# Adding the outputs of the last two experts to the tokens by TensorE from on-chip memory, and reading the other experts' rows earlier

## The chip, the cores and the metric

The kernel runs on one core of a Trainium2 chip. The metric is the device time of one launch in microseconds (us), median of the runs. TensorE is called PE here, its weight loads PEld, VectorE DVE, ScalarE ACT, GpSimd POOL and SyncE SP, as in the profile.

## The reference

One layer of a decoder: RMSNorm, a combined projection, three gated branches, a residual, and then a mixture of 32 experts (4 groups of 8). There are 576 tokens (512 of a prompt, 64 new ones) of 1024 float32 values. Each token picks one group and in it two experts, with weights that are computed from the router's logits. What matters here is the end:

```python
for gi in range(N_GROUPS):
    h = silu(einsum('nd,edf->nef', xt, e_wg[gi])) * einsum('nd,edf->nef', xt, e_wu[gi])
    out = out + einsum('nef,efd->nd', h * comb[:, gi, :, None], e_wd[gi])
h = h + out          # then the final RMSNorm with gain final_g
```

An expert has three weight matrices of 2 MB each (e_wg, e_wu: 1024 x 512; e_wd: 512 x 1024).

## The kernel before

**Routing.** After the branches, DVE ranks the logits and finds for every token its two experts, its place in each expert's list (slot12), and its two weights (c12). PE builds the lists of rows by small products (places at L724 and L726, lists at L734), with products nobody reads in between (`idle_products`, L620). An expert takes up to 64 tokens; if one had more, branches at the end (`general_...`) would work in rounds. They test `some_overflow`, a value read from on-chip memory, and do nothing with this input.

**Experts.** For e = 0 to 31: POOL gathers the expert's rows of the normed tokens from DRAM into xg (two buffers, two halves of a row on partitions 0 to 63 and 64 to 127, L975); PE turns them (`turn_in`, L741), DVE puts them into xs (L901); PE multiplies with gate and up weights (`gate_up`, L625 and L626, in two halves of the contraction, steps "gh" and "gu"); ACT applies silu (L803), DVE multiplies (L919), PE turns the result (`turn_h`, L768), DVE copies it (L929), PE multiplies with the down weights (`down`, L632), DVE copies the block to yo (L924), and POOL scatters its rows into a DRAM tensor, expert_outputs (L984). On PE the order is gate_up(e), turn_in(e+1), down(e-1), turn_h(e). Where two products write different halves of the output's partitions they are issued one after the other and their records overlap.

**Weights.** SP loads them, one DMA of 1 MB for each half matrix (L576), into nine slots of 2 MB, so three experts are in flight. `load(e, n)` loads matrix n of expert e. Loads of experts 0 and 1 and of matrix 0 of expert 2 are issued ahead of the routing's end; `load(2, 1)` waits for the logits; `load(2, 2)` goes into the slot over the routing's tiles and waits for c12 and for the first two gathers to have landed (L592). From expert 3 on, each load waits for the product that frees its slot. All of these loads lie in the one queue of SP.

**End.** When all scatters have landed, SP reads expert_outputs back (L609): for each of five token tiles (four of 128 tokens, one of 64) and each of the two choices one DMA, into yb. DVE adds both with their weights to h (L945, L947: step "sum"), ACT takes the mean square and the root (L813, L815: "sq", "root"), DVE inverts and scales (L937, L939: `final`), SP stores the tile (L613, L615). `final(t-1)` is issued behind sum(t).

Of the kernel before, what the change touches and what calls it, by code (L numbers as in the profile page):

```python
# [26 lines left out]
F32 = mybir.dt.float32  # L27
# [130 lines left out]
def build(nc, x_prompt, x_sample, state_rwkv_S, state_rwkv_shift, cache_mem_k, cache_mem_v, mem_prompt,  # L158
# [6 lines left out]
    with ctx:  # L165
# [40 lines left out]
        ones = sb("ones", [128, 128])  # L206
        before = sb("before", [128, 128])
        same_head = sb("same_head", [128, 128])
        head_mean = sb("head_mean", [128, 128])
# [176 lines left out]
        yo = [sb(f"yo{n}", [128, 512], F32, z3 + 51200 + 2048 * n) for n in range(2)]  # L386

        cu = z + 18432
        tab = route_tile("tab", [128, SPAN, EX], I32)
# [18 lines left out]
        fgb = sb("fgb", [128, D], F32, xnh_at + 32768)  # L408
        yb = [slots[0][:, 0:2048], slots[0][:, 2048:4096], slots[1][:, 0:2048], slots[1][:, 2048:4096], slots[2][:, 0:2048]]
        sqx = sb("sqx", [128, D], F32, z3 + 20480 + 8192)  # L410
# [74 lines left out]
        def before_in_lane(c):  # L485
# [66 lines left out]
        dve_o = Steps(sem("dve_o"), ["wr"] + [x for c in range(OUTS) for x in [("h", c, t) for t in range(5)] + ([("lg", c)] if c < OUTS - 1 else [])])  # L552
        pe_t = Steps(sem("pe_t"), ["pos", "lists"])
        act_t = Steps(sem("act_t"), ["root"] + [("x2", t) for t in range(5)] + ["exp_g", "exp_e"])
        dve_t = Steps(sem("dve_t"), ["clear", "sumsq", "ms", "rstd", "lg", "dg", "sel", "places", "rows", "lists", "addr", "de", "c12"])
        dve_l = Steps(sem("dve_l"), ["even", "gather0", "scatter0", "gather", "scatter"])
# [7 lines left out]
                                     + ([("ht", e)] if e < EX else [])])  # L564
        act_f = Steps(sem("act_f"), [x for t in range(5) for x in (("sq", t), ("root", t))])
        dve_f = Steps(sem("dve_f"), ["clear", ("sum", 0)] + [x for t in range(1, 5) for x in (("sum", t), ("inverse", t - 1), ("y", t - 1))]
                      + [("inverse", 4), ("y", 4)])
# [3 lines left out]
        def moe_sp(sp):  # L571
# [144 lines left out]
        def moe_pe(pe):  # L716
# [18 lines left out]
            pe_t.done(mm, "lists")  # L735
            idle_products(pe, 7, 28)

# [16 lines left out]
            def down(e):  # L754
                dve_e.wait(pe, ("ht", e))
                if e >= 2:
                    dve_e.wait(pe, ("y", e - 2))
                for f in range(2):
                    pe.wait_ge(eslot_loaded[(3 * e + 2) % NSLOT][f], 16 * ((3 * e + 2) // NSLOT + 1))
                    mm = expert_out(pe, psum[4 + e % 2], ht[e % 2], slots[(3 * e + 2) % NSLOT], range(2 * f, 2 * f + 2))  # L760
                pe_m.done(mm, ("d", e))

            def turn_h(e):
# [5 lines left out]
                pe_m.done(mm, ("ht", e))  # L769

            turn_in(0)
            for e in range(EX + 1):
                if e < EX:
                    gate_up(e)
                if e + 1 < EX:
                    dve_e.wait(pe, ("xs", e))
                    turn_in(e + 1)
                if e:
                    down(e - 1)
                if e < EX:  # L780
                    turn_h(e)
            general_pe(pe)

        def moe_act(act, seq):
# [11 lines left out]
            dve_t.wait(act, "de")  # L796
            act_t.done(act.activation(pg[:, 3, :], pg[:, 3, :], ACT.Exp), "exp_e")

            for e in range(EX):
# [5 lines left out]

            dve_f.wait(act, "clear")
            act.activation(rstd[:, 5:6], rstd[:, 6:7], ACT.Sqrt)

            for t, (_, tn) in enumerate(TILES):
                dve_f.wait(act, ("sum", t))  # L810
                if t >= 1:
                    act_f.wait(act, ("sq", t - 1))
                act_f.done(act.activation(sqx[0:tn, :], h[0:tn, t, :], ACT.Square, accum_out=ssq[0:tn, t:t + 1]), ("sq", t))  # L813
                act_f.wait(act, ("sq", t))
                act_f.done(act.activation(rstd[0:tn, t:t + 1], ssq[0:tn, t:t + 1], ACT.Sqrt, bias=rstd[0:tn, 6:7], scale=1.0 / D),  # L815
                           ("root", t))

        def moe_dve(dve, seq):
# [78 lines left out]
            seq(dve.tensor_tensor(c12[:, 0, :], pg[:, 1, :], pg[:, 5, :], ALU.mult))  # L897
            dve_t.done(dve.tensor_tensor(c12[:, 1, :], c12[:, 0, :], pg[:, 3, :], ALU.mult), "c12")

            def normed(to):  # L900
# [33 lines left out]
            def final(t):  # L934
# [5 lines left out]
                                                    ALU.mult, ALU.mult), ("y", t))  # L940

            dve.wait_ge(fg_loaded, 16)
# [56 lines left out]
        def general_sp(sp):  # L999

            pe_m.wait(sp, ("d", EX - 1))
            with sp.If(some_overflow(sp)):
                sp.wait_ge(listed, 160)
                for p in (0, 64):
# [9 lines left out]
        def general_pe(pe):  # L1014
            with pe.If(some_overflow(pe)):
                with pe.Fori(0, EX) as e:
                    with pe.Fori(0, MORE) as j:
                        r = MORE * e + j
                        await_round(pe, more_gathered, 16 * r + 16)
                        for c in range(4):  # L1020
                            mm = pe.transpose(psum[2][:, 128 * c:128 * c + 128], xg[0][:, c:512:4], ident[:, :])
# [3 lines left out]
                        pe_n.done(expert_in(pe, psum[0], xs[0], slots[0], slots[1]), "gu")  # L1025
                        dve_n.wait(pe, "h", r)
# [3 lines left out]
                        act_n.wait(pe, "ht", r)  # L1030
                        pe_n.done(expert_out(pe, psum[4], ht[0], slots[2]), "y")

        def general_act(act):
            dve_e.wait(act, ("h", EX - 1))
            with act.If(some_overflow(act)):
                with act.Fori(0, EX) as e:
                    with act.Fori(0, MORE) as j:
                        r = MORE * e + j
                        pe_n.wait(act, "gu", r)
                        act_n.done(act.activation(sg[:, :], psum[0][64:128, :], ACT.Silu), "silu")  # L1040
                        pe_n.wait(act, "ht", r)
                        act_n.done(act.activation(ht[0][:, :, :], psum[3][:, 0:256].rearrange("p (f n) -> p f n", n=CAP), ACT.Copy), "ht")

        def general_dve(dve):
            with dve.If(some_overflow(dve)):
# [8 lines left out]
                with dve.Fori(0, EX) as e:  # L1054
                    with dve.Fori(0, MORE) as j:
                        r = MORE * e + j
                        pe_n.wait(dve, "t", r)
                        dve_n.done(dve.tensor_tensor(xs[0][:, :, :].rearrange("p c (f n) -> p c f n", n=CAP),
                                                     psum[2][:, :].rearrange("p (c f n) -> p c f n", c=4, n=CAP),
                                                     g2x[:, :, :].rearrange("p f c -> p c f").unsqueeze(3).to_broadcast([128, 4, 2, CAP]), ALU.mult), "xs")  # L1060
                        act_n.wait(dve, "silu", r)
                        dve_n.done(dve.tensor_tensor(h2[:, :], sg[:, :], psum[0][0:64, :], ALU.mult), "h")
                        pe_n.wait(dve, "y", r)
                        dve_n.done(dve.tensor_copy(yo[0][:, :], psum[4][:, :]), "y")

        def general_pool(pool, seq):

            for n in range(2):
                pool.wait_ge(scattered[n], 16 * (EX // 2))
            dve_t.wait(pool, "addr")  # L1070
            pool.wait_ge(far_stored, 16)
            with pool.If(some_overflow(pool)):
# [5 lines left out]
                with pool.Fori(0, EX) as e:  # L1078
                    with pool.Fori(0, MORE) as j:
# [7 lines left out]
                        dve_n.wait(pool, "y", r)  # L1087
                        pool.indirect_dma_start(y_rows, bass.IndirectOffsetOnAxis(is_[:, 0:1], 0), yo[0][:, :], None,
                                                bounds_check=4 * NT - 1, oob_is_err=False).then_inc(more_scattered, 16)
# [1767 lines left out]
```

## Time and profile before

| | |
|---|---|
| median of 3 runs | 1322.78 us (1320.04 to 1323.03) |
| profiled execution, its own time | 1323.27 us |
| its span, first to last instruction | 1321.5 us |
| PE busy | 1184.7 us (90%) |
| DVE busy | 423.4 us (32%) |
| ACT busy | 310.3 us (23%) |
| weights of the experts | 64 DMAs of 1 MB for each of e_wg, e_wu, e_wd |
| read from HBM, written | 273.44 MB, 15.60 MB |

Times inside the execution are us from the start of its span; 1.8 us of its time lie outside. A share of busy time is a mean over stages with different limits: which resource sets the end has to be read stage by stage.

### The profile page before, as it was taken

How to read it: one execution, taken by the hardware profiler on the slowest of the kernel's cores; microseconds unless marked ns; L12 is line 12 of the kernel's file. 1: busy time of each engine (PE TensorE's matmuls, PEld its weight loads, DVE VectorE, ACT ScalarE, POOL GpSimd, SP SyncE). 2: the span in 40 equal slices, each digit the busy share in tenths (PEclk: the TensorE clock that was granted, in tenths of full speed). 3: DMA queues.
4: the chain of work that ended last, by engine and by line, in shares of the span. 5: the costliest groups of instructions: out<-in, count | busy, mean ns of one | idle time of the engine just before them, and what ended most of it. 6: DMA issues, size and time to landing. Idle time of an engine off the chain costs nothing. (4 is left out here: it accounts for less than half of the span.)

```text
span 1321.5 us, 23698 instructions
## 1 busy us (share of the span) xinstructions
PE 1184.7 (90%) x10532; PEld 874.2 (66%) x10532; DVE 423.4 (32%) x731; ACT 310.3 (23%) x518; POOL 93.3 (7%) x132
## 2 busy tenths in 40 slices
PE   6999998999999999999999997999877888878870
PEld 5899898987889879999999785333322333323330
DVE  4347622333345534333334223122111111111116
ACT  5454322332432534322223321000000000000002
POOL 2000000000100010000000000111111111111100
PEclk9989999998999999999999999999999899999995
DMA  7210105000322662232323758999999999999976
GB/s 234 65 32 1 34 6 162 4 3 6 105 87 68 194 195 72 78 91 73 96 73 123 285 197 309 408 419 418 419 420 420 419 420 419 420 420 419 419 322 219
DMA packets 113424, 283.27 MB, mean 214 GB/s; under 512 B 23779, under 2 KB 71093, under 8 KB 88746
## 3 DMA queue, kind: packets, MB, share of 16 engines
q1 hardware_dynamic: 107546, 269.93, 54.2%
q0 software_dynamic: 5120, 9.46, 1.9%
q10 hardware_dynamic: 656, 2.36, 0.4%
q8 instruction: 84, 1.38, 0.4%
q14 instruction: 18, 0.15, 0.0%
HBM read 273.44 MB, written 15.60 MB: 219 GB/s over the span
## 5 line engine op out<-in xcount | busy, mean ns | idle before, releaser
L625 PE MATMUL bank<-slot,xs 128*64 128x512 f32 x512 | 246.8, 631 | 69.2 <-DMA slot<-in_e_wu_dram 68.3
L626 PE MATMUL bank<-slot,xs 128*64 128x512 f32 x512 | 248.0, 633 | 0.0
L625 PEld LDWEIGHTS bank<-slot,xs 128*64 128x64 f32 x512 | 69.3, 144 | 210.9 <-issue 208.0
L1247 PE MATMUL bank<-xnh,wh 128*128 128x256 f32 (+1 forms) x448 | 133.1, 297 | 0.6 <-DVE mt L2745 0.6
L1249 PE MATMUL bank<-xnh,low 128*128 128x256 f32 (+1 forms) x448 | 132.6, 296 | 0.0
L1248 PE MATMUL bank<-xnl,wh 128*128 128x256 f32 (+1 forms) x448 | 132.6, 296 | 0.0
L803 ACT ACTIVATE sg<-bank 64x512 f32<-64x512 f32 x32 | 19.0, 594 | 455.1 <-PE bank L626 455.1
L901 DVE TENSOR_TENSOR xs<-bank,g2x 128x512 f32<-128x512 f32 x32 | 22.1, 692 | 322.1 <-PE bank L741 322.1
L632 PE MATMUL bank<-slot,ht 128*64 128x512 f32 x512 | 116.9, 598 | 0.5 <-DVE ht L929 0.5
L2342 DVE TENSOR_TENSOR low<-ring,wh 128x1536 fp32r<-128x1536 f32 (+1 forms) x45 | 89.9, 2005 | 83.8 <-ACT wh L1983 76.1
L1247 PEld LDWEIGHTS bank<-xnh,wh 128*128 128x128 f32 x448 | 85.0, 190 | 1.3 <-issue 1.2
L1248 PEld LDWEIGHTS bank<-xnl,wh 128*128 128x128 f32 x448 | 85.1, 190 | 0.0
L1249 PEld LDWEIGHTS bank<-xnh,low 128*128 128x128 f32 x448 | 85.0, 190 | 0.0
L1983 ACT ACTIVATE wh<-ring 128x1536 fp32r<-128x1536 f32 (+1 forms) x45 | 75.4, 1682 | 39.2 <-PE bank L1298 20.7
L632 PEld LDWEIGHTS bank<-slot,ht 128*64 128x64 f32 x512 | 34.2, 136 | 59.5 <-issue 50.0
L1353 PE MATMUL bank<-xnh,wh 128*128 128x256 f32 (+1 forms) x224 | 69.6, 311 | 2.8 <-DVE low L2342 2.1
L626 PEld LDWEIGHTS bank<-slot,xs 128*64 128x64 f32 x512 | 69.3, 144 | 0.0
L1354 PE MATMUL bank<-xnl,wh 128*128 128x256 f32 (+1 forms) x224 | 67.4, 301 | 0.0
L1355 PE MATMUL bank<-xnh,low 128*128 128x256 f32 (+1 forms) x224 | 67.4, 301 | 0.0
L1499 PE MATMUL bank<-sx 64*64 64x64 f32 x672 | 57.9, 227 | 6.0 <-issue 3.6
L984 POOL DMA_INDIRECT expert_outputs<-yo,il x32 | 32.5, 1015 | 395.1 <-DVE ht L929 391.3
L1499 PEld LDWEIGHTS bank<-sx 64*64 64x64 f32 x672 | 55.1, 140 | 6.0 <-issue 3.4
(475 smaller groups left out, 2227.5 us busy)
## 6 DMA issues: line engine op xcount, KB each, us to landing
slot<-in_e_wg_dram SPq DMA_DIRECT2D x64, 1024.0 KB, 27.8
slot<-in_e_wu_dram SPq DMA_DIRECT2D x64, 1024.0 KB, 28.3
slot<-in_e_wd_dram SPq DMA_DIRECT2D x64, 1024.0 KB, 28.7
ring<-in_w_in_dram SPq DMA_DIRECT2D x13, 1024.0 KB, 8.6
ring<-in_w_in_dram SPq DMA_DIRECT2D x24, 512.0 KB, 4.3
ring<-in_w_branch_dram SPq DMA_DIRECT2D x24, 256.0 KB, 4.7
kvs<-in_cache_mem_k_dram SPq DMA_DIRECT2D x8, 512.0 KB, 5.8
kvs<-in_cache_mem_v_dram SPq DMA_DIRECT2D x8, 512.0 KB, 5.0
```

The costliest lines, as they stand in the source:

```text
L625: pe.matmul(out[64:128, :], tok, wg[:, FF * k:FF * k + FF], start=(k == 0), stop=(k == KD - 1))
L626: mm = pe.matmul(out[0:64, :], tok, wu[:, FF * k:FF * k + FF], start=(k == 0), stop=(k == KD - 1))
L632: mm = pe.matmul(out[64 * c:64 * c + 64, :], hidden[:, f, :], wd[:, D * f + 512 * c:D * f + 512 * c + 512], start=(f == 0), stop=(f == 3))
L1247: pe.matmul(part, w_h, xh_(k, cols), start=(k == 0), stop=False)
L1248: pe.matmul(part, w_h, xl_(k, cols), start=False, stop=False)
L1249: mm = pe.matmul(part, w_l, xh_(k, cols), start=False, stop=(k == nk - 1))
L1353: pe.matmul(part, whi[:, w_], xnh[:, k, cols], start=(k == 0), stop=False)
L1354: pe.matmul(part, whi[:, w_], xnl[:, k, cols], start=False, stop=False)
L1355: mm = pe.matmul(part, wlo[:, w_], xnh[:, k, cols], start=False, stop=(k == KD - 1))
L1499: mm = pe.matmul(head2(2 * a, q, b), t[q, 1, b, :], t[q, 2, b, :], start=True, stop=True)
L1983: act.activation(unit_high(u), unit_raw(u), ACT.Copy).then_inc(hi_ready, 1)
L2342: dve.tensor_tensor(unit_low(u), unit_raw(u), unit_high(u).bitcast(F32), ALU.subtract)\
```

## The change

Seven edits; "before" names the kernel above.

1. The outputs of experts 30 and 31 are no longer scattered. PE adds their blocks, still in yo, to the tokens: for each tile a matrix wsel (64 places by tokens, holding a token's weight at its place in the expert's list) times yo. The residual h is added in the same PSUM group by a product with the identity (`mix_h`, two products of 512 columns for each tile; `mix_y`, two more for each tile and expert).
2. wsel is made in the routing: six more DVE instructions behind c12 (step "weights"), 20 small PE products that turn the matrices, three ACT copies out of PSUM. Ahead of them are 16 idle products and behind them 8, where there were 28.
3. POOL's order at the start of the experts was gather 0, 1, 2. It becomes gather 0; two scatters of the zeroed buffer xg[1] to the rows of experts 30 and 31 in expert_outputs; a wait until these have landed; gather 1, 2.
4. `load(2, 2)` waits for "weights" in place of c12, and as before for the landing of gathers 0 and 1.
5. SP's reading of expert_outputs waits for the product and the scatter of expert 29 rather than of expert 31. It now goes to slots 6, 7 and 8.
6. ACT multiplies the first choice's rows by the weight (`scaled`), DVE adds the second choice's (`pair`), and sum(t) becomes two DVE additions of PSUM and pair into h.
7. `mix_h` of tiles 0 and 1 is issued ahead of gate_up(31), the rest behind down(31).

```diff
 # SP
-            dve_t.wait(sp, "c12")
+            dve_t.wait(sp, "weights")
             for n in range(2):
                 sp.wait_ge(gathered[n], 16)
             load(2, 2)
...
+            pe_m.wait(sp, ("d", EX - 3))
+            for n in range(2):
+                sp.wait_ge(scattered[n], 16 * (EX // 2 - 1))
+            sp.wait_ge(cleared, 32)
             general_sp(sp)
-            for n in range(2):
-                sp.wait_ge(scattered[n], 16 * (EX // 2))
 # PE, routing
-            idle_products(pe, 7, 28)
+            idle_products(pe, 7, 16)
+            dve_t.wait(pe, "weights")
+            for i in range(2):
+                for t, (_, tn) in enumerate(TILES):
+                    to = psum[6 - 2 * i][:, 128 * t:128 * t + tn] if t < 4 else psum[5][:, 64 * i:64 * i + 64]
+                    for p in (0, 64):
+                        mm = pe.matmul(to[p:p + 64, :], wcol[0:tn, 5 * i + t, :], ident[0:tn, 0:tn], start=True, stop=True)
+            pe_t.done(mm, "weights")
+            idle_products(pe, 7, 8)
 # PE, experts
+            def mix_h(t):
+                tn = TILES[t][1]
+                for c in range(2):
+                    mm = pe.matmul(psum[MIX_BANK[t][c]][0:tn, :], ident[0:tn, 0:tn], h[0:tn, t, 512 * c:512 * c + 512],
+                                   start=True, stop=False, skip_group_check=True)
+                return mm
+            def mix_y(t, i):
+                t0, tn = TILES[t]
+                for c in range(2):
+                    mm = pe.matmul(psum[MIX_BANK[t][c]][0:tn, :], wsel[64 * c:64 * c + 64, i, t0:t0 + tn], yo[i][64 * c:64 * c + 64, :],
+                                   start=False, stop=(i == 1), skip_group_check=True)
+                return mm
...
+                if e == EX - 1:
+                    dve_e.wait(pe, ("xs", e))
+                    mix_h(0)
+                    mix_h(1)
                 if e < EX:
                     gate_up(e)
...
             general_pe(pe)
+            dve_e.wait(pe, ("y", EX - 2))
+            for t in range(2):
+                mix_y(t, 0)
+            mix_h(2)
+            mix_y(2, 0)
+            dve_e.wait(pe, ("y", EX - 1))
+            for t in range(5):
+                if t == 3:
+                    mix_h(3)
+                    mix_y(3, 0)
+                if t == 4:
+                    dve_f.wait(pe, ("sum", 0))
+                    pe_y.done(mix_h(4), "h4")
+                    pe_y.wait(pe, "h4")
+                    mix_y(4, 0)
+                pe_y.done(mix_y(t, 1), ("mix", t))
 # ACT, end
+            def scaled(t):
+                tn = TILES[t][1]
+                act.wait_ge(yb_loaded[t][0], 16)
+                act_f.done(act.activation(yb[t][0:tn, 0:D], yb[t][0:tn, 0:D], ACT.Identity, scale=c12[0:tn, 0, t:t + 1]), ("scaled", t))
+            for t in range(4):
+                scaled(t)
             for t, (_, tn) in enumerate(TILES):
+                if t == 1:
+                    scaled(4)
                 dve_f.wait(act, ("sum", t))
 # DVE, end
+            for t in range(4):
+                pair(t)
             for t, (_, tn) in enumerate(TILES):
-                dve.wait_ge(yb_loaded[t][0], 16)
-                seq(dve.scalar_tensor_tensor(h[0:tn, t, :], yb[t][0:tn, 0:D], c12[0:tn, 0, t:t + 1], h[0:tn, t, :], ALU.mult, ALU.add))
-                dve.wait_ge(yb_loaded[t][1], 16)
-                dve_f.done(dve.scalar_tensor_tensor(h[0:tn, t, :], yb[t][0:tn, D:2 * D], c12[0:tn, 1, t:t + 1], h[0:tn, t, :],
-                                                    ALU.mult, ALU.add), ("sum", t))
+                if t == 1:
+                    pair(4)
+                dve_f.wait(dve, ("pair", t))
+                pe_y.wait(dve, ("mix", t))
+                for c in range(2):
+                    cols = slice(512 * c, 512 * c + 512)
+                    last = dve.tensor_tensor(h[0:tn, t, cols], psum[MIX_BANK[t][c]][0:tn, :], yb[t][0:tn, cols], ALU.add)
+                dve_f.done(last, ("sum", t))
                 if t >= 1:
                     final(t - 1)
 # POOL
-            for e in range(3):
+            gather(0)
+            for e in (EX - 2, EX - 1):
+                pool.indirect_dma_start(y_rows, bass.IndirectOffsetOnAxis(il[:, 1, e:e + 1].bitcast(U32), 0), xg[1][:, :], None,
+                                        bounds_check=4 * NT - 1, oob_is_err=False).then_inc(cleared, 16)
+            pool.wait_ge(cleared, 32)
+            for e in (1, 2):
                 gather(e)
-            for e in range(EX):
+            for e in range(EX - 2):
```

The overflow branches get other buffers and banks; they stay untaken.

## Rows read from the trace of the kernel before

**Rows 1.** The page: GB/s moved by DMA in 40 equal slices of 33 us.
```profile
GB/s 234 65 32 1 34 6 162 4 3 6 105 87 68 194 195 72 78 91 73 96 73 123 285 197 309 408 419 418 419 420 420 419 420 419 420 420 419 419 322 219
```

**Rows 2.** Windows over experts and end: busy us (instructions) by engine, PEclk, DMA share, GB/s.
```profile
825.00:1272.00 447.00, 379.21 (x1688) 142.92 (x1686) 70.97 (x123) 18.18 (x31) 59.19 (x58) 0.97 1.01 418
...
1280.00:1287.50 7.50, 6.98 (x34) 2.64 (x32) 1.70 (x3) 1.88 (x2) 0.98 (x1) 1.00 0.23 94
1287.50:1293.60 6.10, 2.00 (x10) 0.49 (x8) 0.75 (x2) 0.20 (x1) 0.98 (x1) 1.00 0.11 38
...
1297.80:1318.30 20.50, 0.00 (x0) 0.00 (x0) 19.41 (x20) 7.22 (x15) 0.00 (x0) 0.50 0.83 282
```

**Rows 3.** Timeline of the end: start, us taken, engine, line, operation.
```profile
1289.55 0.69 DVE L924 COPY yo<-bank 128x512 f32<-128x512 f32 x1 [3.76 <-PE bank L632]
1290.73 0.06 DVE L932 MEMSET rstd<- 128x1 f32 x1 [0.49 <-issue]
...
1291.02 0.98 POOL L984 DMA_INDIRECT expert_outputs<-yo,il  x1 [3.80 <-DVE yo L924]
1293.71 5.11 SPq L609 DMA_DIRECT2D slot<-expert_outputs  x10
1297.78 1.28 DVE L945 SCALAR_TENSOR_TENSOR h<-slot,c,h 128x1024 f32<-128x1024 f32 x1 [6.99 <-DMA slot<-expert_outputs]
...
1313.93 1.28 DVE L947 SCALAR_TENSOR_TENSOR h<-slot,c,h 64x1024 f32<-64x1024 f32 x1
...
1315.32 1.28 DVE L939 SCALAR_TENSOR_TENSOR h<-h,rstd,fgb 128x1024 f32<-128x1024 f32 x1
...
1316.43 0.29 ACT L815 ACTIVATE rstd<-ssq,rstd 64x1 f32<-64x1 f32 x1
...
1316.94 1.27 DVE L939 SCALAR_TENSOR_TENSOR h<-h,rstd,fgb 64x1024 f32<-64x1024 f32 x1
1318.25 0.50 SPq L615 DMA_DIRECT2D out_dram<-h  x1
```

**Rows 4.** DMA issues, from 1290 to 1322 and from 1271 to 1274: median us to landing.
```profile
expert_outputs<-yo,il POOLq DMA_INDIRECT x1, 2.6
...
expert_outputs<-yo,il POOLq DMA_INDIRECT x1, 6.7
```

**Rows 5.** Timelines of SP, POOL, DVE and PE from the routing to expert 0.
```profile
805.20 0.80 SPq L576 DMA_DIRECT2D slot<-in_e_wu_dram  x2
814.60 0.81 SPq L576 DMA_DIRECT2D slot<-in_e_wd_dram  x2
...
808.30 1.00 POOL L975 DMA_INDIRECT xg<-normed_tokens,il  x1 [0.30 <-issue]
...
802.06 0.82 DVE L878 TENSOR_TENSOR place<-iota_f,slot 128x640 f32<-128x640 f32 x1
...
807.28 0.17 DVE L898 TENSOR_TENSOR c<-c,pg 128x5 f32<-128x5 f32 x1
...
804.69 6.52 PE L620 MATMUL bank<-before,ones 128*128 128x128 f32 x56
814.40 0.75 PE L741 MATMUL bank<-ident,xg 128*128 128x128 f32 x4 [3.19 <-DMA xg<-normed_tokens,il]
```

**Rows 6.** Windows of the start of the experts, columns as in rows 2.
```profile
816.00:821.00 5.00, 5.00 (x16) 1.54 (x18) 0.00 (x0) 0.00 (x0) 0.92 (x1) 0.66 0.93 387
821.00:823.50 2.50, 2.50 (x14) 0.86 (x12) 0.00 (x0) 0.00 (x0) 0.00 (x0) 1.00 0.62 175
...
833.00:835.00 2.00, 2.00 (x12) 0.85 (x8) 0.00 (x0) 0.49 (x1) 0.00 (x0) 1.00 0.88 225
...
816.00:819.40 3.40, 3.40 (x9) 0.96 (x11) 0.00 (x0) 0.00 (x0) 0.92 (x1) 0.50 0.90 371
```

**Rows 7.** Timeline of PE around gate_up(31) and down(31).
```profile
1270.41 0.69 PE L768 MATMUL bank<-ident,h 64*128 64x64 f32 x4
...
1277.63 0.61 PE L625 MATMUL bank<-slot,xs 128*64 128x512 f32 x1 [1.65 <-DMA slot<-in_e_wu_dram]
...
1285.85 3.65 PE L632 MATMUL bank<-slot,ht 128*64 128x512 f32 x16 [0.52 <-DVE ht L929]
```

**Rows 8.** DVE by form, and one ACT row: the nearest to the new operations.
```profile
L699 DVE TENSOR_TENSOR h<-h,bank 128x512 f32<-128x512 f32 x8 | 5.5, 687 | 19.7 <-PE bank L1303 19.7
...
792.06 1.13 ACT L790 ACTIVATE x<-h,rstd 128x1024 f32<-128x1024 f32 x1
```

More of the change, by code:

```diff
@@ L386, in build @@
         yo = [sb(f"yo{n}", [128, 512], F32, z3 + 51200 + 2048 * n) for n in range(2)]
+        wsel = sb("wsel", [128, 2, NT], F32, late_at)
+        yg = sb("yg", [128, 512], F32, z3 + 55296)
+        cu = z + 18432
+        wcol = route_tile("wcol", [128, 2 * 5, CAP])
+        late = route_tile("late", [128, 2, 2 * 5])
+        late_row = route_tile("late_row", [128, 2, 5])
+        late_c = route_tile("late_c", [128, 2, 5])
+        assert cu <= z + 23040
         cu = z + 18432
@@ L552, in build @@
         dve_o = Steps(sem("dve_o"), ["wr"] + [x for c in range(OUTS) for x in [("h", c, t) for t in range(5)] + ([("lg", c)] if c < OUTS - 1 else [])])
-        pe_t = Steps(sem("pe_t"), ["pos", "lists"])
-        act_t = Steps(sem("act_t"), ["root"] + [("x2", t) for t in range(5)] + ["exp_g", "exp_e"])
-        dve_t = Steps(sem("dve_t"), ["clear", "sumsq", "ms", "rstd", "lg", "dg", "sel", "places", "rows", "lists", "addr", "de", "c12"])
+        pe_t = Steps(sem("pe_t"), ["pos", "lists", "weights"])
+        pe_y = Steps(sem("pe_y"), [("mix", t) for t in range(4)] + ["h4", ("mix", 4)])
+        cleared = sem("cleared")
+        act_t = Steps(sem("act_t"), ["root"] + [("x2", t) for t in range(5)] + ["exp_g", "exp_e", "weights"])
+        dve_t = Steps(sem("dve_t"), ["clear", "sumsq", "ms", "rstd", "lg", "dg", "sel", "places", "rows", "lists", "addr", "de", "c12", "weights"])
         dve_l = Steps(sem("dve_l"), ["even", "gather0", "scatter0", "gather", "scatter"])
@@ L564, in build @@
                                      + ([("ht", e)] if e < EX else [])])
-        act_f = Steps(sem("act_f"), [x for t in range(5) for x in (("sq", t), ("root", t))])
-        dve_f = Steps(sem("dve_f"), ["clear", ("sum", 0)] + [x for t in range(1, 5) for x in (("sum", t), ("inverse", t - 1), ("y", t - 1))]
+        act_f = Steps(sem("act_f"), [("scaled", t) for t in range(4)] + [("sq", 0), ("root", 0), ("scaled", 4)]
+                      + [x for t in range(1, 5) for x in (("sq", t), ("root", t))])
+        dve_f = Steps(sem("dve_f"), ["clear"] + [("pair", t) for t in range(4)] + [("sum", 0), ("pair", 4)]
+                      + [x for t in range(1, 5) for x in (("sum", t), ("inverse", t - 1), ("y", t - 1))]
                       + [("inverse", 4), ("y", 4)])
@@ L755, in down @@
                 dve_e.wait(pe, ("ht", e))
+                if e == 0:
+                    act_t.wait(pe, "weights")
                 if e >= 2:
@@ L797, in moe_act @@
             act_t.done(act.activation(pg[:, 3, :], pg[:, 3, :], ACT.Exp), "exp_e")
+            pe_t.wait(act, "weights")
+            for i in range(2):
+                act.activation(wsel[:, i, 0:SEQ], psum[6 - 2 * i][:, :], ACT.Copy)
+            act_t.done(act.activation(wsel[:, :, SEQ:NT], psum[5][:, 0:2 * NS].rearrange("p (i n) -> p i n", i=2), ACT.Copy), "weights")
             for e in range(EX):
@@ L804, in moe_act @@
             general_act(act)
-            dve_f.wait(act, "clear")
-            act.activation(rstd[:, 5:6], rstd[:, 6:7], ACT.Sqrt)
+            act.activation(rstd[:, 5:6], ones[:, 0:1], ACT.Sqrt)
+            def scaled(t):
[4 more added lines that the diff above has]
+                scaled(t)
             for t, (_, tn) in enumerate(TILES):
+                if t == 1:
+                    scaled(4)
                 dve_f.wait(act, ("sum", t))
@@ L898, in moe_dve, with for_both @@
             dve_t.done(dve.tensor_tensor(c12[:, 1, :], c12[:, 0, :], pg[:, 3, :], ALU.mult), "c12")
+            dve_t.wait(dve, "c12")
+            chosen = oh12[:, :, :, EX - 2:EX].rearrange("p k t i -> p i (k t)")
+            def for_both(ap):
+                return ap.rearrange("p k t -> p (k t)").unsqueeze(1).to_broadcast([128, 2, 10])
+            seq(dve.scalar_tensor_tensor(late[:, :, :], for_both(slot12[:, :, :]), 1.0, chosen, ALU.add, ALU.mult))
+            seq(dve.scalar_tensor_tensor(late_row[:, :, :], late[:, :, 0:5], -1.0, late[:, :, 5:10], ALU.add, ALU.add))
+            seq(dve.tensor_tensor(late[:, :, :], for_both(c12[:, :, :]), chosen, ALU.mult))
+            seq(dve.tensor_tensor(late_c[:, :, :], late[:, :, 0:5], late[:, :, 5:10], ALU.add))
+            seq(dve.tensor_tensor(wcol[:, :, :], iota_f[:, :].unsqueeze(1).to_broadcast([128, 10, CAP]),
+                                  late_row[:, :, :].rearrange("p i t -> p (i t)").unsqueeze(2).to_broadcast([128, 10, CAP]), ALU.is_equal))
+            dve_t.done(dve.tensor_tensor(wcol[:, :, :], wcol[:, :, :],
+                                         late_c[:, :, :].rearrange("p i t -> p (i t)").unsqueeze(2).to_broadcast([128, 10, CAP]),
+                                         ALU.mult), "weights")
             def normed(to):
@@ L999, in general_sp @@
         def general_sp(sp):
-            pe_m.wait(sp, ("d", EX - 1))
             with sp.If(some_overflow(sp)):
+                pe_m.wait(sp, ("d", EX - 1))
                 sp.wait_ge(listed, 160)
@@ L1031, in general_pe @@
                         pe_n.done(expert_out(pe, psum[4], ht[0], slots[2]), "y")
+                dve_n.wait(pe, "y", EX * MORE - 1)
         def general_act(act):
@@ L1039, in general_act @@
                         pe_n.wait(act, "gu", r)
-                        act_n.done(act.activation(sg[:, :], psum[0][64:128, :], ACT.Silu), "silu")
+                        act_n.done(act.activation(sg[:, :], psum[1][64:128, :], ACT.Silu), "silu")
                         pe_n.wait(act, "ht", r)
```

24 lines of the change are left out of this document (16 added, 8 removed).

## The prediction

> **What bounds the kernel now.** I read the page first. Its slices show DMA rising to about 420 GB/s in the last third and staying there until the one before the last [rows 1]. Windows then split that third. From 825 to 1272 us DMA is busy for the whole 447 us at 418 GB/s, while PE is busy for 379 [rows 2]: the experts' weights set the pace, PE waits for them. So a microsecond in which SP's queue is empty at the start of the experts comes back at their end, unless another gap shrinks. From 1280 to 1287.5 the share is only 0.23 [rows 2]: most of the 16 engines have run dry and a few still carry weights, until about 1287. The timeline of the end shows what comes after: yo of expert 31 copied at 1290.24, its scatter issued at 1291.02, ten reads of expert_outputs from 1293.71, DVE's first addition at 1297.78, DVE busy for 19.4 of the next 20.5 us, the last store issued at 1318.25 [rows 2, 3]. DVE's three passes of 1.28 us for each tile are the end's pace once data is there.
>
> The profiled execution took 1323.27 us, span 1321.5. That is 0.5 above the median of 1322.78; I work out a difference of spans and apply it to the median. About 0.3%, 4.0 us, is what a measurement of this kernel can tell from no change.
>
> **The start (edits 2, 3, 4).** DVE's six instructions: two over 128x640 at 0.82, four tiny ones at 0.17 [rows 5], together 2.3 us behind c12, done at 809.8. Today load(2, 2) is issued at 814.6, so this wait isn't the last one. On PE the 16 idle products end at 808.4 (6.52 us for 28 is 0.233 each), the wait for "weights" ends at 809.8, the 20 small products have no like; they have 128 columns as the idle ones, so at most 20 x 0.233 = 4.7 us, and half of it if the two halves of the partitions overlap; 8 idle ones are 1.9. PE is free at 814.1 to 816.4, against 814.4 when turn_in(0) begins [rows 5]. In return PE has no idle stretch ahead of expert 0: today it is idle for 3.2 us and then runs 816 to 819.4 at a granted clock of 0.50, 1.2 GHz [rows 5, 6], which costs about 1.7 us. Expert 0 comes out between 1.7 earlier and 0.3 later, and neither matters while SP is the late one. The three ACT copies stand ahead of silu(0), where ACT is idle.
>
> SP is late because of POOL. gather(0) is issued at 806.75 and gather(1) at 808.30; in its place come two scatters, 1.0 us each with 0.3 between, issued at 808.3 and 809.6. POOL then stands still until both have landed, and behind it stand gathers 1 and 2. An indirect DMA lands after 6.7 us when weights fill the queues and after 2.6 when they are empty [rows 4]; here the 2 MB issued at 805.2 drain at about 813. From below: landed at 814.6, as the gathers do today; from above: 809.6 + 6.7 = 816.3. I take 815.5. gather(1) goes out then into empty queues: 2.6 us gives 818.5 (817.3 at best); at 6.7 it would be 822.9. So load(2, 2) moves from 814.6 to about 818.5, its data from 816 to 819.9. By 819.9 the kernel before has moved 3.9 us x 387 GB/s = 1.51 MB [rows 6], 3.6 us at 420. Two gaps give back part, since the later loads will already be queued: 821 to 823.5 at 175 GB/s (1.5 us lost today) and 833 to 835 at 225 (0.9). Net shift of the weight stream: s = 3.6 - 2.4 = +1.2 us. Ends: +0.1 with 817.3, +5.2 with 822.9 (then the first gap is gone too).
>
> **gate_up(31) (edit 7).** A product of 512 float32 columns over all partitions isn't in the rows. A down expert is 8 products in 3.65 us, issued in overlapping pairs [rows 7]: 0.86 a pair or a lone one; four idle products give 0.93 for 512 columns. mix_h of two tiles is 4 x 0.86 = 3.4 us. Today PE is through turn_h(30) at 1271.1, begins gate_up(31) at 1272.3 when its weights are there, ends its first half 3.7 later, and waits 1.65 us for the second half's weights until 1277.63 [rows 7]. With the shift: 1272.3 + 3.4 + 3.45 for the first half = 1279.2, the weights are there at 1278.8. So 0.4 us later than the shift alone: down(31) ends at 1289.5 + 1.6 = 1291.1, yo at 1291.9. Without the slack the whole 3.4 would count.
>
> **Reading expert_outputs (edit 5).** down(29) is done at 1270.4; its scatter, issued at 1272.0 , lands 6.7 later [rows 4], 1279.9 with the shift. SP then issues ten reads in 5.1 us. Engines that are dry start at once, but a read counts as landed when the last of its 16 engines is done, and the late engines carry weights until 1287.0 + 1.2 = 1288.2. Behind that stand tiles 0 to 3, eight reads of 512 KB, 4.19 MB: 10.0 us at 420 GB/s; today's reads, with stores among them, take about 11.5. I take 10.5, and 1.0 from the last data to the landing. Tile 3 is there at 1299.7 (1297.7 to 1302 by the ends without the shift's own).
>
> The Trainium skill (DMA: Bandwidth & Descriptors, Latency and other measured facts) says that two of the 16 engines are usually slower than the rest. The trace agrees in kind: share 0.23 in 1280 to 1287.5. By a reading without laggards tile 3 would be there some 6 us earlier; what that gives is the second rival.
>
> **The end (edits 1, 6).** DVE does pair(0) to pair(3) ahead of sum(0), 1.28 each, and keeps up with the reads: pair(3) ends at 1299.7 + 1.3 = 1301.0. PE must have mix(0) by then: it leaves down(31) at 1291.1, reads the overflow value (0.5 as on DVE) [rows 3], then does eight products and two more for mix(0): 10 x 0.86 = 8.6, so 1300.2. Covered with 0.8 to spare. sum(0) is two additions of 0.69 [rows 8], 1.35: it ends at S = 1302.35.
>
> Then a stall is new: pair(4) stands ahead of sum(1) and waits for scaled(4), which ACT issues behind sq(0) and root(0). ACT's root is ready 1.5 us behind a sum (1315.21 to 1316.72) [rows 3], scaled(4) is 1.13 [rows 8]: DVE stands still for 2.6, pair(4) takes 1.28. Then sum(1) to sum(4) at 1.33 and final(0) to final(2) at 1.40 (sum(4)'s end to final(3)'s in rows 3): 5.3 + 4.2. sum(4) ends at S + 13.4. From there it is as today: 3.0 to the end of final(4), 3.3 for the store. The span ends at S + 19.7 = 1322.0. Before, DVE's first addition at 1297.78 to the end of the last sum was 17.4; after, from pair(3)'s end it is 14.7. That saves only 2.7 us, and its start, 1301.0, is 3.2 later than today's.
>
> **Sum.** -2.7 + 3.2 = +0.5 us: 1323.2. The ten reads come 14 us earlier, but the engines that decide reach them only when their weights are through; waiting for all four tiles before the first sum, and ACT's order on tile 4, eat what remains.
>
> **Rivals.**
> 1. Slower: the wait on the clears. gather(1) lands as the gathers do today, 6.7 us after issue, though its queues are empty. SP's load(2, 2) comes at 822.9, s = 5.2 instead of 1.2, +4.5 in all: 1327.2. For it: no gather here lands faster than 6.2. Against it: each of them had megabytes of weights ahead, and the scatter on empty queues took 2.6. It decides beyond 822.
> 2. Faster: no late engine for the reads. Tile 3 lands at 1281 + 1.2 + 10.5 + 1.0 = 1293.7, pair(3) ends at 1295.0. Then mix(0) decides. If PE's products of 64 rows run two at a time, its ten take 4 x 0.86 + 2 x 0.86 = 5.2 and mix(0) is there at 1296.8: S = 1298.2, span 1317.9, or 1316.8 with s = 0.1, that is 1319.1 to 1318.0. If they run one by one, S = 1301.6 and the time is 1322.4, no change. For it: most engines are dry at 1281. Against it: 0.23 of them aren't. The Trainium skill (TensorE: Matmul & The Clock Gate, Part 3: Packing small matmuls) says that products in distinct row groups run concurrently; the rows show it only for halves of the output's partitions (down's pairs). By it mix(0) would be 3.4 us earlier, and nothing changes in my sum.
> 3. Slower: PE at half clock in the mix. It granted 0.50 after 3.2 idle us at the start [rows 5, 6]. Were it to do so behind down(31), ten products take 17.2, S = 1310, time 1331. Against it: PE has no gap over 1.2 us there.
>
> **Chances.** Forecast, within 0.3%: 0.60. Rival 1: 0.13. Rival 2 with packing: 0.20, without: 0.03, inside "same". Rival 3: 0.04. Faster 0.20, same 0.63, slower 0.17. The forecast's own range is 1319.5 to 1326 (s at 0.1, reads at 10.0, landing 0.5; s at 3, reads at 11.5). With rivals 1 and 2: 1318.0 to 1327.5.
>
> **What would show it.** load(2, 2) issued near 818.5; weights 1.2 us later at the end; pair(3) bound by its read and ending near 1301; DVE idle for 2.6 us ahead of pair(4); mix(0) ready before pair(3). I am wrong if the reads land well ahead of 1299, if the weight stream shifts by more than 3 us, or if DVE waits on PE in sum(0).

## The result and the profile after

The changed kernel took 1326.55 us (median of 14 runs, 1324.94 to 1328.59), the kernel before 1323.17 (14 runs, 1320.04 to 1326.31). The ratio is 1.0025, 95% interval 1.0016 to 1.0034: slower by 3.3 us, inside the 0.3% that I had called no change, and yet clear of zero. The forecast was 1323.2. Its own range was 1319.5 to 1326, and the result lies 0.6 us above that; it is inside the range with the rivals, 1318.0 to 1327.5. The profiled execution of the changed kernel was the fastest of its 14 (1324.94), the one of before a typical one, so the two spans differ by less than the medians: 1323.0 against 1321.5.

First the end. The timeline of the changed kernel (start, us taken, engine, line, operation):

```profile
1287.55 3.65 PE L648 MATMUL bank<-slot,ht 128*64 128x512 f32 x16 [0.52 <-DVE ht L1016]
1291.14 1.99 PE L807 MATMUL bank<-yo,wsel 64*128 64x512 f32 x8
1293.05 1.98 PE L800 MATMUL bank<-h,ident 128*128 128x512 f32 x4
...
1291.25 0.69 DVE L1011 COPY yo<-bank 128x512 f32<-128x512 f32 x1 [3.76 <-PE bank L648]
1292.54 1.28 DVE L1033 SCALAR_TENSOR_TENSOR slot<-slot,c 128x1024 f32<-128x1024 f32 x1
1294.03 1.28 DVE L1033 SCALAR_TENSOR_TENSOR slot<-slot,c 128x1024 f32<-128x1024 f32 x1 [0.20 <-DMA slot<-expert_outputs]
1298.05 1.29 DVE L1033 SCALAR_TENSOR_TENSOR slot<-slot,c 128x1024 f32<-128x1024 f32 x1 [2.74 <-DMA slot<-expert_outputs]
1301.38 1.28 DVE L1033 SCALAR_TENSOR_TENSOR slot<-slot,c 128x1024 f32<-128x1024 f32 x1 [2.05 <-DMA slot<-expert_outputs]
1302.59 1.28 DVE L1046 TENSOR_TENSOR h<-bank,slot 128x512 f32<-128x512 f32 x2
1306.45 1.28 DVE L1033 SCALAR_TENSOR_TENSOR slot<-slot,c 64x1024 f32<-64x1024 f32 x1 [2.58 <-ACT slot L875]
...
1281.05 6.28 SPq L625 DMA_DIRECT2D slot<-expert_outputs  x10
...
1319.72 0.50 SPq L631 DMA_DIRECT2D out_dram<-h  x1
```

These answer to [rows 3, 7]. SP reads expert_outputs 12.7 us earlier than before, 1281.05 against 1293.71. But of DVE's four pairs (L1033) the second, third and fourth each wait for their read, the fourth until 1301.38; only then comes the first sum (L1046); and ahead of pair(4) DVE stands idle for 2.58 us, put down to ACT's scaled(4). In the kernel before, DVE's first addition began at 1297.78.

Windows over the same stretch show what the reads did (busy us by engine, PEclk, DMA share, GB/s):

```profile
1287.50:1290.00 2.50, 2.45 (x12) 0.92 (x14) 0.00 (x0) 0.01 (x1) 0.00 (x0) 1.00 1.01 403
1290.00:1292.50 2.50, 2.50 (x12) 0.83 (x10) 0.75 (x2) 1.14 (x1) 0.00 (x0) 1.00 1.02 415
1292.50:1295.00 2.50, 2.50 (x10) 0.71 (x6) 2.26 (x2) 1.15 (x1) 0.00 (x0) 1.00 1.06 279
1295.00:1297.50 2.50, 2.50 (x13) 1.24 (x14) 0.31 (x1) 0.99 (x1) 0.00 (x0) 1.00 0.59 138
1297.50:1300.00 2.50, 2.50 (x10) 0.87 (x6) 1.29 (x1) 0.16 (x1) 0.00 (x0) 1.00 0.26 74
1300.00:1302.50 2.50, 2.50 (x10) 0.69 (x8) 1.12 (x1) 1.15 (x1) 0.00 (x0) 1.00 0.11 41
```

At 1292.5 comes a spell in which all engines are busy (share 1.06) and move only 279 GB/s. Then most are done (0.59, 0.26), and the last few carry the last tiles until 1302. The reads ended late because a few engines were late, and later than I had reckoned. The share is a mean over the 16 engines, so it shows how many are still busy and not which.

The start of the experts, SP, POOL and PE:

```profile
805.35 1.16 SPq L590 DMA_DIRECT2D slot<-in_e_wu_dram  x2
818.96 0.80 SPq L590 DMA_DIRECT2D slot<-in_e_wd_dram  x2
...
806.73 1.25 POOL L1074 DMA_INDIRECT xg<-normed_tokens,il  x1 [17.31 <-DVE pg L962]
808.28 1.02 POOL L1079 DMA_INDIRECT expert_outputs<-xg,il  x1 [0.30 <-issue]
809.61 1.26 POOL L1079 DMA_INDIRECT expert_outputs<-xg,il  x1 [0.31 <-issue]
815.66 1.04 POOL L1074 DMA_INDIRECT xg<-normed_tokens,il  x1 [4.79 <-PE bank L765]
...
810.06 2.64 PE L758 MATMUL bank<-ident,wcol 128*64 128x128 f32 x40 [1.55 <-DVE wcol L983]
814.52 0.69 PE L765 MATMUL bank<-ident,xg 128*128 128x128 f32 x4
```

gather(1) is issued at 815.66 in place of 808.30, behind the clears, and load(2, 2) at 818.96 in place of 814.60 [rows 5]. The windows that answer to [rows 6]:

```profile
816.00:821.00 5.00, 5.00 (x24) 1.77 (x26) 0.00 (x0) 0.00 (x0) 1.71 (x2) 1.00 0.41 100
821.00:823.50 2.50, 2.50 (x14) 0.93 (x10) 0.00 (x0) 0.38 (x1) 0.00 (x0) 1.00 1.02 426
...
833.00:835.00 2.00, 2.00 (x12) 0.84 (x8) 0.00 (x0) 0.47 (x1) 0.00 (x0) 1.00 1.04 434
```

From 816 to 821 DMA moves 100 GB/s where it had moved 387. The gaps of the kernel before at 821 and 833 are filled (426 and 434 against 175 and 225), as forecast.

To compare executions I count from the issue of gather(0), since the work ahead of it ended between 804.3 and 807.7 us in the profiled executions. "Weights" below is the start of the copy of yo of expert 31, counted from there; "end" is from that copy's start to the end of the span. For the kernel before: 1289.55 - 806.75 = 482.8 and 1321.5 - 1289.55 = 32.0. For the changed one 484.5 and 31.8. So in the profiled executions the whole difference is 1.7 us at the weights, and the end, which the change was about, gave 0.2.

### The profile page after: what moved, and what is told of

Same layout as the page of the kernel before. It is cut to its first block and busy times, and to the rows that moved or that the text cites. A ratio compares the mean times of both kernels' runs of the same rounds, so it can differ in the third digit from the quotient of the medians.

```text
span 1323.0 us, 23906 instructions
## 1 busy us (share of the span) xinstructions
PE 1208.8 (91%) x10624; PEld 881.5 (67%) x10624; DVE 425.9 (32%) x742; ACT 317.2 (24%) x526; POOL 93.2 (7%) x132
## 5 line engine op out<-in xcount | busy, mean ns | idle before, releaser
L641 PE MATMUL bank<-slot,xs 128*64 128x512 f32 x512 | 251.6, 641 | 62.1 <-DMA slot<-in_e_wu_dram 60.6
L642 PE MATMUL bank<-slot,xs 128*64 128x512 f32 x512 | 252.8, 644 | 0.0
L1088 POOL DMA_INDIRECT expert_outputs<-yo,il x30 | 30.6, 1019 | 380.9 <-DVE ht L1016 380.9
```

Of the source, the lines that this page charges most:

```text
L641: pe.matmul(out[64:128, :], tok, wg[:, FF * k:FF * k + FF], start=(k == 0), stop=(k == KD - 1))
L642: mm = pe.matmul(out[0:64, :], tok, wu[:, FF * k:FF * k + FF], start=(k == 0), stop=(k == KD - 1))
```

## The experiments

All but one (e7) are edits of the changed kernel. Times are medians of 5 to 12 executions. Ratios are to the kernel before, measured on the same chip; the changed kernel's is 1.0025. Where a time is given as so much less than the changed kernel's, it is the difference of the two ratios, and each ratio's interval is 1 to 2 us to either side.

**Clears without a wait (e1_clears_behind).** POOL zeroes another buffer, and the clears stand behind the gathers.

```diff
+            seq(pool.memset(yg[:, :], 0.0))
             dve_t.wait(pool, "lists")
...
-            gather(0)
-            for e in (EX - 2, EX - 1):
-                pool.indirect_dma_start(y_rows, ..., xg[1][:, :], ...).then_inc(cleared, 16)
-            pool.wait_ge(cleared, 32)
-            for e in (1, 2):
-                gather(e)
+            for e in range(3):
+                gather(e)
+            for e in (EX - 2, EX - 1):
+                pool.indirect_dma_start(y_rows, ..., yg[:, :], ...).then_inc(cleared, 16)
```

> The changed kernel, but the two clearing scatters read another zeroed buffer and stand behind gathers 0 to 2 on POOL, with no wait. Theory A (the clears hold up gather 1 and with it SP, and the shift of the weight stream reaches the end): load(2, 2) goes from 818.96 back to about 814.6, the last experts' loads come 1.2 to 2.5 us earlier (more than the 1.2 of the shift, since PE keeps its full clock and asks earlier), and the time falls by as much against the changed kernel's 1326.5: 1324 to 1325.3. Rival B (the end is set by the reads' own slowness, not by when the weights are through): below 0.5 us.

Measured: 1323.17 us, ratio 1.0001 (0.9992 to 1.0010), 3.2 us less than the changed kernel by the ratios. Its POOL and SP, and the copy of yo of expert 31:

```profile
804.33 1.25 POOL L1075 DMA_INDIRECT xg<-normed_tokens,il  x1 [0.88 <-DVE pg L962]
805.88 1.45 POOL L1075 DMA_INDIRECT xg<-normed_tokens,il  x1 [0.30 <-issue]
...
812.12 0.80 SPq L590 DMA_DIRECT2D slot<-in_e_wd_dram  x2
...
1286.21 0.69 DVE L1011 COPY yo<-bank 128x512 f32<-128x512 f32 x1 [3.76 <-PE bank L648]
```

load(2, 2) comes 7.8 us behind gather(0), as before (7.9), where the changed kernel had 12.2. "Weights" is 1286.21 - 804.33 = 481.9: 2.6 us less than the changed kernel's, 0.9 less than before. "End" is 30.6, 1.2 less than the changed kernel's. Theory A holds; the gain in time is somewhat over its upper 2.5, within the interval.

**The clears and the wait alone, in the kernel before (e7_clears_in_before).** Nothing else is changed:

```diff
-            for e in range(3):
-                gather(e)
+            gather(0)
+            for e in (EX - 2, EX - 1):
+                pool.indirect_dma_start(y_rows, ..., xg[1][:, :], ...).then_inc(cleared, 16)
+            pool.wait_ge(cleared, 32)
+            for e in (1, 2):
+                gather(e)
```

> The kernel before with one edit: the two clearing scatters from the zeroed buffer and POOL's wait for them between gather 0 and gather 1 (the rows are written again later, so nothing else changes). Theory A (this wait alone shifts the weight stream): load(2, 2) comes 3.5 to 4.5 us later counted from gather 0, the end 1.2 to 3.5 us later, ratio to before 1.001 to 1.0027. Rival B (what makes the changed kernel slower than before is at its end): no difference beyond the interval.

Measured: 1324.76 us, ratio 1.0010 (0.9999 to 1.0021), +1.3 us. The interval touches 1, so the times alone don't show it. In the trace gather(0) is issued at 806.45, and:

```profile
819.10 0.81 SPq L577 DMA_DIRECT2D slot<-in_e_wd_dram  x2
...
1290.92 0.69 DVE L925 COPY yo<-bank 128x512 f32<-128x512 f32 x1 [3.76 <-PE bank L633]
```

"Weights" is 484.5, +1.7, the value of the changed kernel. All the profiled executions together say the same. In the six with the wait (the changed kernel, e2 to e5, e7) "weights" is 483.4 to 485.0, in the five with the clears behind the gathers (e1, e8 to e11) it is 481.8 to 482.4, and in the kernel before it is 482.8. The two groups don't overlap, and their means are 2.2 us apart. A wait on POOL, with SP behind it, carries through more than 450 us of weight stream to the end.

**Tile 4 later (e2_tile4_later).**

```diff
-                if t == 1:
+                if t == 2:
                     scaled(4)
...
-                if t == 1:
+                if t == 2:
                     pair(4)
```

> The changed kernel, but scaled(4) stands behind root(1) on ACT and pair(4) behind final(0) on DVE. Theory A (DVE's 2.58 us idle ahead of pair(4) lie on the path, and sum(1) can go in them): the gap of 2.58 falls below 0.3 and the time by 2.2 to 2.6 us. Rival B (the output stores or the reads of tile 4 take its place): a new wait of about that size ahead of pair(4) or final(0), gain below 1 us.

Measured: 1325.13 us, ratio 1.0005 (0.9995 to 1.0016), 2.6 us less than the changed kernel by the ratios, with intervals of 1 us to each side. By the trace the gain is smaller than theory A's: DVE still waits for ACT, 0.35 us ahead of final(0) and 0.92 ahead of pair(4), where the two sums now follow each other and so do ACT's two squares:

```profile
1305.79 0.16 DVE L1024 RECIPROCAL rstd<-rstd 128x1 f32<-128x1 f32 x1 [0.35 <-ACT rstd L887]
...
1308.20 1.28 DVE L1033 SCALAR_TENSOR_TENSOR slot<-slot,c 64x1024 f32<-64x1024 f32 x1 [0.92 <-ACT slot L875]
```

2.58 - 0.35 - 0.92 = 1.3 us are taken off the path. The stall was real, and about half of it moved to other places.

**Reads later (e3_reads_later).**

```diff
-            pe_m.wait(sp, ("d", EX - 3))
+            pe_m.wait(sp, ("d", EX - 2))
```

> The changed kernel, but SP waits for down(30) in place of down(29) before it reads expert_outputs, so the ten reads are issued from about 1286.5 in place of 1281. Theory A (a read is landed when the last engines are, and these carry weights until 1288): pair(3) starts at most 1.5 us later, time 0 to +1.5 us. Rival B (the reads' end follows their issue): pair(3) and the time move by about 5 us.

Measured: 1328.51 us, ratio 1.0044 (1.0029 to 1.0060), 2.5 us more than the changed kernel. The reads were issued at 1287.15, 6.1 us later. The fourth pair started 12.7 us behind the copy of yo (1303.63 - 1290.91), against 10.1: 2.6 later. So neither holds as written, and under half of the delay reaches the end. The windows show what bounds the reads here:

```profile
1297.50:1300.00 2.50, 2.50 (x8) 0.68 (x5) 0.23 (x1) 0.81 (x1) 0.00 (x0) 1.00 1.01 410
1300.00:1302.50 2.50, 2.16 (x9) 0.69 (x8) 1.05 (x1) 0.90 (x1) 0.00 (x0) 1.00 0.95 213
1302.50:1305.00 2.50, 0.00 (x0) 0.00 (x0) 1.37 (x2) 0.25 (x1) 0.00 (x0) 1.00 0.07 23
```

There is no tail of a few engines here: nearly all are busy until 1302.5 and then all are done. Issued that late, the reads end by what all engines move together. In the changed kernel the engines with no weights left could begin at 1281, and a few late ones set the end (shares 0.59, 0.26, 0.11).

**Wide reads (e5_wide_reads).** One DMA with 8 KB for each partition in place of two of 4 KB; pair(t) waits for that one, too.

```diff
-                for k in range(2):
-                    sp.dma_start(yb[t][0:tn, D * k:D * k + D], y_d.rearrange("(n k) d -> n k d", k=2)[t0:t0 + tn, k, :])\
-                        .then_inc(yb_loaded[t][k], 16)
+                sp.dma_start(yb[t][0:tn, :], y_d.rearrange("(n k) d -> n (k d)", k=2)[t0:t0 + tn, :]).then_inc(yb_loaded[t][0], 16)
```

> The changed kernel, but each token tile's two rows are read by one DMA of 8 KB for each partition, where two DMAs of 4 KB were issued. A packet of 8 KB took about 0.28 us and one of 4 KB 0.16, so at full rate the reads are a tenth faster. Theory A (the reads that end last set pair(3), and they are slower than the weights because of their size and their place in time): pair(3) starts 1 to 2 us earlier relative to yo of expert 31, time 1 to 2 us less than the changed kernel. Rival B (scaled(t) now waits for both rows, and the slow spell comes from the memory, not from the size): within 1 us, or up to 1 us more.

Measured: 1327.37 us, ratio 1.0026 (1.0014 to 1.0037), no difference from the changed kernel. The same spell, in its windows:

```profile
1292.50:1295.00 2.50, 2.50 (x10) 0.91 (x9) 1.89 (x3) 1.12 (x1) 0.00 (x0) 1.00 1.09 315
1295.00:1297.50 2.50, 2.50 (x11) 0.92 (x11) 0.01 (x1) 1.09 (x1) 0.00 (x0) 1.00 0.71 138
```

Half as many DMAs of twice the row don't remove it. Nor was a tenth to be gained at full rate: from 1290 to 1292.5 the wide reads moved 426 GB/s at a share of 1.01, and the reads of 4 KB 415 at 1.02. pair(3) starts 11.6 us behind the copy of yo (1303.91 - 1292.36), against 10.1, since ACT's scaled(t) now waits for both rows. So what rival B said of the times holds; that the spell comes from the memory is not shown.

**Sums between the pairs (e4_sums_between).** DVE does pair 0, pair 1, sum 0, sum 1, final 0, pair 2, sum 2, final 1, and so on.

```diff
 # ACT
-            for t in range(4):
+            for t in range(2):
                 scaled(t)
...
-                if t == 1:
-                    scaled(4)
+                if t in (1, 2, 3):
+                    scaled(t + 1)
 # DVE
-            for t in range(4):
+            for t in range(2):
                 pair(t)
...
-                if t == 1:
-                    pair(4)
+                if t > 1:
+                    pair(t)
```

> The changed kernel, but only pair(0) and pair(1) stand ahead of sum(0); pair(t) of tiles 2 to 4 stands directly ahead of sum(t) on DVE, scaled(t) directly ahead of sq(t-1) on ACT. Theory A (waiting for tile 3 before the first sum, plus the stall on tile 4, cost what the early reads bring): first sum at about 1297, set by mix(0); span about 1318, time 4 to 5.5 us less than the changed kernel. Rival B (sums meet the late reads one by one, so DVE waits for each tile): each pair from tile 2 on waits for its read, gain below 2.6 us.

Measured: 1321.05 us, ratio 0.9983 (0.9971 to 0.9994), 5.5 us less than the changed kernel and 2.3 less than the kernel before. DVE in its timeline, from the first sum on:

```profile
1296.63 2.48 DVE L1046 TENSOR_TENSOR h<-bank,slot 128x512 f32<-128x512 f32 x4 [1.76 <-PE bank L807]
1299.46 0.16 DVE L1024 RECIPROCAL rstd<-rstd 128x1 f32<-128x1 f32 x1 [0.35 <-ACT rstd L887]
1299.66 1.28 DVE L1026 SCALAR_TENSOR_TENSOR h<-h,rstd,fgb 128x1024 f32<-128x1024 f32 x1
1300.86 1.28 DVE L1033 SCALAR_TENSOR_TENSOR slot<-slot,c 128x1024 f32<-128x1024 f32 x1
1302.18 1.29 DVE L1046 TENSOR_TENSOR h<-bank,slot 128x512 f32<-128x512 f32 x2
```

The first sum starts at 1296.63, 6.0 us earlier, and from there DVE waits for nothing but 0.35 and, at the last root, 0.15 us. No pair from tile 2 on waits for a read: tile 2 is asked for at 1300.86, when ACT had already scaled it (1299.34). The reads were early enough; the changed kernel's DVE waited for tile 3 before it made its first sum. Theory A holds.

**Both cures (e8_clears_and_sums, and again as e11_two_cures_again).** e1's and e4's edits together.

> The changed kernel with both cures: clearing scatters behind gathers 0 to 2 without a wait, and pair(t) of tiles 2 to 4 directly ahead of sum(t). Theory A (the two costs are apart, one at the start, one at the end, and add): 3.3 + 5.3 = 8.6 us less than the changed kernel, ratio to before about 0.996, faster than both kernels. Rival B (both free the same wait): no better than the second alone, 0.998.

> The kernel with the two cures once more, on the chip of the one above, so that the two can be compared there. 0.9963 again, between 0.995 and 0.998.

Measured: 1318.10 us, ratio 0.9963 (0.9946 to 0.9979), and a second time, beside e10, 1318.74 us, 0.9967 (0.9956 to 0.9978). The two costs are apart and add, within the intervals: 1.0025 less 0.0024 less 0.0042 would be 0.9959. The version is 4.4 to 4.9 us faster than the kernel before and some 8 faster than the changed one.

**All three (e9_all_three).** With e5's reads too.

> As the one before, and with the reads of 8 KB for each partition. With sums between the pairs DVE no longer waits for the late reads, so theory A says the wide reads add nothing: within 0.5 us of the kernel with the two cures. Rival B (late reads still decide now and then): 1 to 2 us less.

Measured: 1319.29 us, ratio 0.9968 (0.9952 to 0.9983), no difference from the two cures (0.9963 and 0.9967), as theory A said.

**Mix 0 and 1 first (e10_mix_first).** With both cures DVE still waited 1.79 us for mix(0).

```diff
             for t in range(2):
                 mix_y(t, 0)
-            mix_h(2)
-            mix_y(2, 0)
             dve_e.wait(pe, ("y", EX - 1))
             for t in range(5):
-                if t == 3:
-                    mix_h(3)
-                    mix_y(3, 0)
+                if t in (2, 3):
+                    mix_h(t)
+                    mix_y(t, 0)
```

> The kernel with the two cures, and on PE mix_h(2) and mix_y(2, 0) behind mix 0 and mix 1 in place of ahead of them. There DVE waited 1.8 us for mix(0) (PE's products of tile 2 stood ahead, 4 at 0.43 to 0.5 and 2 packed). Theory A (mix(0) is what opens the end once the sums stand between the pairs): the wait falls below 0.3, sum(0) starts 1.5 to 1.8 us earlier counted from yo of expert 31, time 1.2 to 1.8 us less than the kernel with the two cures, ratio to before about 0.995. Rival B (the late reads of tile 2 take its place): sum(2) or pair(2) waits for its read instead, gain below 0.5 us.

Measured: 1317.63 us, ratio 0.9960 (0.9946 to 0.9974), against 0.9967 for the kernel with the two cures on the same chip. The intervals overlap, so in the times it isn't shown. In the trace of DVE it is:

```profile
1288.88 0.69 DVE L1009 COPY yo<-bank 128x512 f32<-128x512 f32 x1 [3.76 <-PE bank L648]
1290.06 0.06 DVE L1017 MEMSET rstd<- 128x1 f32 x1 [0.49 <-issue]
1290.17 1.28 DVE L1031 SCALAR_TENSOR_TENSOR slot<-slot,c 128x1024 f32<-128x1024 f32 x1
1291.67 1.28 DVE L1031 SCALAR_TENSOR_TENSOR slot<-slot,c 128x1024 f32<-128x1024 f32 x1 [0.21 <-DMA slot<-expert_outputs]
1292.87 2.48 DVE L1044 TENSOR_TENSOR h<-bank,slot 128x512 f32<-128x512 f32 x4
```

sum(0) follows pair(1) without a wait, 4.0 us behind the copy of yo, against 5.8 without the edit (1294.84 - 1289.02 in e11). "End" is 1313.8 - 1288.88 = 24.9 us against 1315.8 - 1289.02 = 26.8 without the edit and 32.0 in the kernel before.

## Why the prediction was right, and where its sizes were off

The time came out within 0.3% of the forecast, though 0.6 us above the forecast's own range. The mechanism forecast for the start and the end (the wait on the clears, the late engines, the wait for tile 3, the stall on tile 4) is what the traces show. The size wasn't right: +0.4 us forecast, +3.3 measured, a slowdown where I had said no change. Two steps were off, the reads and mix(0).

- **The clears shift the weight stream by 1.2 us.** gather(1) was forecast at 815.5 and came at 815.66; load(2, 2) at 818.5, came at 818.96; down(31) was to end at 1291.1 and ended at 1291.2 (1287.55 + 3.65). With gate_up(31)'s 0.4 the forecast was +1.6 for yo of expert 31; counted from gather(0) it was +1.7. The trace bears out the split: turn_h(30) came 1.2 us later than before (1271.65 against 1270.41), yo of expert 31 1.7. But e7, which has no mix_h, stands at +1.7 as well, so the 0.4 is within what one execution can tell. e7 shows that the wait does it (+1.7 in the trace), e1 that it can be had back. Rival 1, a landing after 6.7 us, didn't come: gather(1) landed 3.2 us after its issue, on empty queues.
- **mix_h ahead of gate_up(31).** Two tiles took 3.70 us, forecast 3.4, and gate_up(31) began at 1275.90 where 1275.7 was forecast. It then ran without the wait of 1.65 us for the second half's weights, as forecast.
- **The late engines decide the reads, tile 3 there at 1299.7.** This is the term that was mis-sized. Tile 3's second read was there at 1301.38, when pair(3) could start, 1.7 us late; pair(3) ended at 1302.66, forecast for 1301.0. Of the 1.7 the weights gave 0.3: the last of them were there for PE at 1288.89, 1.5 us later than before (1287.42), for the 1.2 of the sum. The other 1.4 are the reads' own. The 10.5 us for four tiles was taken as a steady stream; in fact came the spell of 279 GB/s at full share, and then the last engines by themselves. How much of the 1.4 the spell cost isn't shown. SP's first read was late as well, at 1281.05 for 1279.9. The scatter landed when it should, 6.6 us after its issue at 1273.26. The 1.2 us behind it, where SP's branch on the overflow value now stands, was in no term. As to mechanism it held: e3 shows that reads issued 6.1 us later cost 2.5, not 6.
- **mix(0) at 1300.2, hidden behind pair(3).** It was hidden, but by far more than 0.8 us: in e4, where PE's order is the same, sum(0) starts at 1296.63 as soon as mix(0) is there. The products of 64 rows on different halves of the partitions overlap, as rival 2 had them: four of them took 1.99 us (L807 at 1291.14) where 3.4 was forecast. The Trainium skill (TensorE: Matmul & The Clock Gate, Part 3: Packing small matmuls) says that products in distinct row groups run concurrently; this trace agrees, with 0.50 us each against 0.99 for the full products of L800. The forecast had counted them one by one. That the miss cost nothing is due to the reads: DVE was waiting for them and not for PE.
- **A stall of 2.6 ahead of pair(4).** 2.58. From the end of sum(0), 1303.87, to the end of the span was 19.1 us, forecast 19.7.
- **No half clock in the mix (rival 3).** PEclk is 1.00 in each window from 1287.5 to 1302.5. At the start the 0.50 behind PE's idle stretch went, as forecast; a later one came in this execution, see the last section.

Span against span the forecast was +0.5 and the trace has +1.5: the reads were 1.7 later than forecast and what follows them 0.7 shorter. The other 1.9 us, between +1.5 for these two executions and +3.4 for the medians, stay open. The profiled execution of the changed kernel was its fastest of 14; that its reads or the work ahead of the experts usually end later is likely, since gather(0) varied by 3.4 us and the start of pair(3) behind yo, without the reads' edits, by 1.2 (8.9 in e1, 10.1 here) between the profiled executions; but no run shows it.

So where did the gain go? The reads were issued 12.7 us earlier. At the end DVE's order cost 5.5 us (e4), since the first sum stood behind the last whole tile and tile 4 behind ACT; the stall of 2.6 us on tile 4 is part of that (e2). At the start the wait for the clears cost 1.3 (e7) to 3.2 us (e1) in a stage that has no slack. With both taken out the change is worth 4.4 to 4.9 us (e11, e8).

## What to carry to other kernels

When transfers are moved earlier, look at the order in which their consumers ask for them: a consumer that takes all of them before it starts is paced by the last one, whose last engine may carry other work. A cheap one-off job, such as clearing rows, doesn't belong between two instructions on a queue when another queue waits for the second; behind them, with its own buffer, it cost nothing that the trace of e1 shows. In a stage bound by DMA from end to end, such a wait was paid at the very end, hundreds of microseconds later (e7).

## What the runs showed of the hardware

- The half clock at the start of the experts. Before, PE idled for 3.2 us and was granted 0.50 (1.2 GHz) from 816 to 819.4 [rows 6]. In the changed kernel PE is busy there and has 1.00. In this execution 0.50 comes in expert 1's products instead, behind an idle stretch of 1.37 us and the short transposes around it:

```profile
825.70:829.10 3.40, 3.40 (x9) 1.00 (x10) 0.42 (x1) 0.00 (x0) 0.00 (x0) 0.50 0.98 412
```

  That isn't a rule of this kernel. In e2 and e3, with the same start and the same idle stretch of 1.37 us, the same products were granted 1.00 (825 to 830); in e4 it was 0.57 and in e5 0.65 from 826 to 829. e7, which keeps the routing and the idle stretch of the kernel before, was granted 0.54 from 816 to 819.4. So filling the idle stretch took away the 0.50 behind it in each kernel that has the fill, and whether another follows expert 0 differs from execution to execution.

- The reads of a tensor that the scatters had written have a spell in which all engines are busy and move little. In the changed kernel and in each of its edits but e3 one window of 2.5 us, close to the reads' end, has a share of 1.05 to 1.12 and moves 272 to 382 GB/s. In e3, issued later, the low window is the last, 0.95 and 213. The kernel before has one as well (1306 to 1309, share 1.07, 224 GB/s), but there a store of the output had been issued at 1304.92, so it isn't reads alone. The width of the reads doesn't matter (e5). Its cause is open.
